# Input x and output laid out by token tile, another order of the first loads, and the second x tile in halves behind weight chunks

**Trace summary.** One profiled execution on the slowest core, in us unless ns is written; L12 is line 12 of the kernel. 1 busy time (PEld: TensorE's weight loads), 2 busy tenths in 40 slices (PEclk: granted clock), 3 DMA queues, 4 the chain that ended last, 5 costly groups with the idle time before them and its releaser, 6 DMA issues.

```text
span 1113.6 us, 19177 instructions; the slowest of 8 cores (1109.8 to 1113.6 us)
## 1 busy us (share of the span) xinstructions
PE 948.4 (85%) x6012; PEld 408.9 (37%) x6112; DVE 910.3 (82%) x1532; ACT 779.1 (70%) x935; POOL 99.5 (9%) x111
## 2 busy tenths in 40 slices
PE   0379999999998978878989989889989999888886
PEld 0035444444444434323433434334334344332222
DVE  0563778989848457999999999999999999978886
ACT  0225435336455237999999999999999999976793
POOL 0022311211345010000000000000000000000000
PEclk9989999999999989989999999999999999999998
DMA  8989883772340012020011020020020020102104
GB/s 208 221 192 168 176 262 100 211 199 83 96 77 1 1 20 39 1 39 1 2 15 24 2 39 2 1 39 1 2 39 2 1 39 1 20 1 77 53 25 151
DMA packets 26978, 73.13 MB, mean 66 GB/s; under 512 B 2176, under 2 KB 2176, under 8 KB 26880
## 3 DMA queue, kind: packets, MB, share of 16 engines
q1 hardware_dynamic: 19392, 48.83, 14.3%
q0 software_dynamic: 7488, 23.07, 12.4%
HBM read 84.47 MB, written 8.39 MB: 83 GB/s over the span
## 4 chain that ended last, share of the span: by engine, by line
PE 54%; ACT 14%; issue 12%; DVE 12%; DMA 5%; SPq 1%; DVEq 0%; ACTq 0%
PE ps L661 14%; PE ps L623 9%; PE ps L568 5%; PE ps L702 4%; PE ps L711 4%; ACT scratch_sb L883 4%; PE ps L574 4%; DMA xT_sb<-modT 4%; ACT scratch_sb L868 4%; PE ps L729 4%; PE ps L690 3%; PE ps L632 3%; PE ps L735 2%; ACT scratch_sb L873 2%; DVE wch_sb L962 1%
## 5 line engine op out<-in xcount | busy, mean ns | idle before, releaser
L883 ACT ACTIVATE scratch_sb<-ps 128x2048 bf16<-128x2048 f32 (+1 forms) x160 | 275.0, 1719 | 37.6 <-PE ps L735 19.5
L623 PE MATMUL ps<-xn_sb,wch_sb 128*128 128x512 bf16 x753 | 180.6, 381 | 25.4 <-DVE scratch_sb L986 9.6
L1112 DVE TENSOR_TENSOR scratch_sb<-scratch_sb 128x2048 bf16<-128x2048 bf16 (+1 forms) x160 | 177.5, 1110 | 4.0 <-ACT scratch_sb L868 3.7
L661 PE MATMUL ps<-xn_sb,scratch_sb 128*128 128x512 bf16 x746 | 171.9, 379 | 1.2
L868 ACT ACTIVATE scratch_sb<-ps 128x1024 bf16<-128x1024 f32 (+1 forms) x160 | 152.1, 950 | 17.7 <-PE ps L711 16.9
L873 ACT ACTIVATE scratch_sb<-scratch_sb 128x1024 bf16<-128x1024 bf16 (+1 forms) x160 | 158.2, 989 | 0.0
L1096 DVE TENSOR_SCALAR scratch_sb<-scratch_sb 128x2048 bf16<-128x2048 bf16 (+1 forms) x160 | 101.3, 633 | 29.2 <-ACT scratch_sb L883 28.5
L623 PEld LDWEIGHTS ps<-xn_sb,wch_sb 128*128 128x128 bf16 x768 | 73.1, 98 | 118.1 <-issue 38.6
L729 PE MATMUL ps<-scratch_sb 64*128 64x512 bf16 (+1 forms) x640 | 91.4, 363 | 20.7 <-ACT scratch_sb L883 20.7
L661 PEld LDWEIGHTS ps<-xn_sb,scratch_sb 128*128 128x128 bf16 x768 | 74.5, 98 | 88.4 <-issue 0.2
L1118 DVE TENSOR_TENSOR scratch_sb<-scratch_sb 128x1024 bf16<-128x1024 bf16 (+1 forms) x160 | 100.5, 628 | 0.3
(11 more groups left out here) (92 smaller groups left out, 1162.6 us busy)
## 6 DMA issues: line engine op xcount, KB each, us to landing
xn_sb<-modT SPq DMA_DIRECT2D x44, 512.0 KB, 5.3
xT_sb<-modT SPq DMA_DIRECT2D x20, 512.0 KB, 14.1
wch_sb<-wB POOLq DMA_DIRECT2D x16, 512.0 KB, 7.8
xT_sb<-xT SPq DMA_DIRECT2D x3, 2048.0 KB, 18.9
scratch_sb<-wA POOLq DMA_DIRECT2D x12, 512.0 KB, 13.8
outT<-xT_sb SPq DMA_DIRECT2D x3, 2048.0 KB, 7.2
wch_sb<-wA POOLq DMA_DIRECT2D x4, 512.0 KB, 12.4
xT_sb<-xT POOLq DMA_DIRECT2D x4, 512.0 KB, 6.2
```

The costliest lines, as they stand in the source:

```text
L623: m = e.matmul(bank(t), lhsT=wch[:, buf, kc, g * 128:(g + 1) * 128], rhs=xn[:, t.tt, kc, :], start=(kc == 0), stop=(kc == 7))
L661: i = e.matmul(ps[:, (4 * k + gi) % 6, :], lhsT=WCH(j)[:, kc, g * 128:(g + 1) * 128], rhs=xn[:, tt, kc, :], start=(kc == 0), stop=(kc == 7))
L883: e.activation(out=Xb[:, u % NX, :, :, c0:TT].rearrange("p a b c -> p (a b) c"), in_=ps[:, 0:4, c0:TT], func=AF.Exp, scale=0.125).then_inc ...
L1112: e.tensor_tensor(out=Xs, in0=Xs, in1=Pb[:, s % 2, None, :, c0s:TT].to_broadcast([128, 2, 2, TT - c0s]), op=ALU.mult).then_inc(s_A, 1)
```

**Old kernel.**

| | before |
|---|---|
| time, median of 3 runs | 1117.87 us |
| profiled execution, its own time | 1115.09 us |
| its span, slowest core (cores: 1109.8 to 1113.6) | 1113.6 us |
| TensorE matmul busy | 948.4 us (85%) |
| VectorE busy | 910.3 us (82%) |
| ScalarE busy | 779.1 us (70%) |
| moved by DMA | 73.13 MB, 66 GB/s over the span |
| read from HBM | 84.47 MB |

**Task.**

```python
def short_conv_layer(x, c, mod_w, mod_b, norm_g, w_in, conv_w, w_out):
    shift, scale, gate = modulation(c, mod_w, mod_b, 3)      # silu(c) @ mod_w + mod_b
    h = modulated_norm(x, norm_g, shift, scale)              # rmsnorm(x, g) * (1 + scale) + shift
    b_gate, c_gate, u, z = jnp.split(h @ w_in, 4, axis=-1)
    y = b_gate * causal_dwconv(c_gate * u, conv_w)
    y = y * jax.nn.silu(z)
    return x + gate[:, None, :] * (y @ w_out)

def reference(x, c, ...):            # x (8, 2048, 1024), c (8, 1024), float32
    x = short_conv_layer(x, c, ...)                          # w_in 1024 x 4096
    kv_shift, kv_scale = modulation(c, kv_mod_w, kv_mod_b, 2)
    k, v = split_heads of modulated_norm(x, ...) @ w_kv
    x = stick_breaking_layer(x, c, k, v, ...)                # 16 heads of 64, blocks of 128 queries
    return rmsnorm(x, final_norm_g)
```

**Modification.** The arrays for x and the output change from [128, 8, S] to [128, NTT, 8, TT], in HBM and in SBUF, so that the 4096 float32 values of one token tile lie in one piece of 16 KB on each partition, where there were 8 pieces of 2 KB at a distance of 8 KB. Every access to xT is rewritten for it, and the host arranges the arrays accordingly.

The first 16 modulation chunks use ten buffers in place of six; the four new ones lie in the xn tiles 1 and 2, whose normalisation now waits until they are reduced. Weight chunk 1 is issued once modulation chunk 6 has landed (before: the first x tile), weight chunk 2 once modulation chunk 13 has (before: 7), and weight chunks 3 and 4 directly after it (before: at step 0). The loads behind steps 0, 1 and 2 (weight chunks 3 and 4, 5, 6 and 7) become weight chunk 5 at step 0 and 6 and 7 at step 1. The second x tile is loaded in two halves of 1 MB, the first when weight chunk 2 has landed, the second when weight chunk 3 has.

```diff
-STAGES = [i % 6 for i in range(30)] + [(6, 7, 4, 5)[i % 4] for i in range(22)] + [8, 9, 6, 7] + [8, 9] * 4
-NSTG = 10
+AHEAD = (0, 1, 2, 3, 4, 5, 8, 9, 10, 11)
+STAGES = [AHEAD[i % 10] for i in range(16)] + [i % 6 for i in range(16, 30)] + [(6, 7, 4, 5)[i % 4] for i in range(22)] + [8, 9, 6, 7] + [8, 9] * 4
+NSTG = 12
 LAST_IN = {b: max(i for i in range(64) if STAGES[i] == b) for b in range(NSTG)}
+AHEAD_IN = {tt: max(i for i in range(16) if STAGES[i] in bs) for tt, bs in ((1, (8, 9)), (2, (10, 11)))}
...
-LOADS = {0: (3, 4), 1: (5,), 2: (6, 7)}
+LOADS = {0: (5,), 1: (6, 7)}
...
-    xT_d = dram("xT", [128, 8, S], "ExternalInput")
+    xT_d = dram("xT", [128, NTT, 8, TT], "ExternalInput")
...
-    out_d = dram("outT", [128, 8, S], "ExternalOutput")
+    out_d = dram("outT", [128, NTT, 8, TT], "ExternalOutput")
...
-        xT = sb("xT_sb", [128, 8, S], F32)
+        xT = sb("xT_sb", [128, NTT, 8, TT], F32)
...
             if b < 4:
-                return xT[:, 2 * b:2 * b + 2, 3 * TT:]
-            tt, b = (3, 0, 1)[(b - 4) // 2], b % 2
+                return xT[:, 3, 2 * b:2 * b + 2, :]
+            tt, b = (3, 0, 1, 2)[(b - 4) // 2], b % 2
...
             load(wA_d, 0, WCH(0), s_w[0])
-            w.wait_ge(s_x[0], 16)
+            w.wait_ge(s_m[buf_of(6)], 16 * nth_of[6])
             load(wA_d, 1, WCH(1), s_w[1])
 
-            w.wait_ge(s_m[buf_of(7)], 16 * nth_of[7])
-            load(wA_d, 2, WCH(2), s_w[2])
+            w.wait_ge(s_m[buf_of(13)], 16 * nth_of[13])
+            for j in (2, 3, 4):
+                load(wA_d, j, WCH(j), s_w[j])
...
             def x_in(t):
-                e.dma_start(out=xT[:, :, tl(t)], in_=xT_d[:, :, tl(t)]).then_inc(s_x[t], 16)
+                e.dma_start(out=xT[:, t], in_=xT_d[:, t]).then_inc(s_x[t], 16)
...
                 if i == 16:
-                    x_in(1)
+                    for h in range(2):
+                        w.wait_ge(s_w[2 + h], 32)
+                        e.dma_start(out=xT[:, 1, 4 * h:4 * h + 4, :], in_=xT_d[:, 1, 4 * h:4 * h + 4, :]).then_inc(s_x[1 + 3 * h], 16)
                     w.wait_ge(s_w[6], 32)
...
                 if freed_at(i) > 0:
                     w.wait_ge(s_red, freed_at(i))
-                elif buf_of(i) >= 6:
+                if i >= 30 and buf_of(i) >= 6:
                     w.wait_ge(s_g[3], 8 if buf_of(i) < 8 else 16)
...
                     if not NORMS[no][1]:
-                        w.wait_ge(s_x[NORMS[no][0]], 64 if NORMS[no][0] == 3 else 16)
+                        w.wait_ge(s_x[4 if no == 1 and c >= 4 else NORMS[no][0]], 64 if NORMS[no][0] == 3 else 16)
...
                     if norm:
-                        if NORMALIZE[k] == 3:
-                            w.wait_ge(s_red, 1 + LAST_IN[5])
+                        w.wait_ge(s_red, 1 + (LAST_IN[5] if NORMALIZE[k] == 3 else AHEAD_IN[NORMALIZE[k]]))
```

More of the change, by code:

```diff
@@ L382, in build_nc @@
         s_c, s_v = sem("s_c"), sem("s_v")
-        s_x = [sem("s_x%d" % t) for t in range(NTT)]
+        s_x = [sem("s_x%d" % t) for t in range(NTT + 1)]
         s_m = [sem("s_modin%d" % k) for k in range(NSTG)]
@@ L460, in pool @@
                     c = 2 * (k - 14)
-                    e.dma_start(out=xT[:, c:c + 2, tl(3)], in_=xT_d[:, c:c + 2, tl(3)]).then_inc(s_x[3], 16)
+                    e.dma_start(out=xT[:, 3, c:c + 2, :], in_=xT_d[:, 3, c:c + 2, :]).then_inc(s_x[3], 16)
                 w.wait_ge(s_sz, k + 1)
@@ L477, in pool @@
                     for c in range(c0, c1):
-                        e.tensor_tensor(out=xn[:, tt, c, :], in0=xT[:, c, tl(tt)], in1=rstd[:, no % 2, :], op=ALU.mult).then_inc(s_nP, 1)
+                        e.tensor_tensor(out=xn[:, tt, c, :], in0=xT[:, tt, c, :], in1=rstd[:, no % 2, :], op=ALU.mult).then_inc(s_nP, 1)
                 if k in (25, 26):
@@ L539, in sync @@
                         w.wait_ge(s_fx, t.at["fx"])
-                        e.dma_start(out=out_d[:, :, tl(t.tt)], in_=xT[:, :, tl(t.tt)]).then_inc(s_res, 16)
+                        e.dma_start(out=out_d[:, t.tt], in_=xT[:, t.tt]).then_inc(s_res, 16)
             for c in range(0, 8, 2):
                 w.wait_ge(s_fx, 24 + c + 2)
-                e.dma_start(out=out_d[:, c:c + 2, tl(3)], in_=xT[:, c:c + 2, tl(3)]).then_inc(s_res, 16)
+                e.dma_start(out=out_d[:, 3, c:c + 2, :], in_=xT[:, 3, c:c + 2, :]).then_inc(s_res, 16)
             w.wait_ge(s_res, 16 * 7)
@@ L773, in squares @@
                         w.wait_ge(s_xa, 8 * tt + c + 1)
-                    e.activation(out=dst[:, c % ring, :], in_=xT[:, c, tl(tt)], func=AF.Square).then_inc(s_sq, 1)
+                    e.activation(out=dst[:, c % ring, :], in_=xT[:, tt, c, :], func=AF.Square).then_inc(s_sq, 1)
             def rsqrt(no, r, src=BG):
@@ L925, in normalize_a @@
                 for c in cs:
-                    e.scalar_tensor_tensor(out=xn[:, tt, c, :], in0=xT[:, c, tl(tt)], scalar=der[:, GMA + c:GMA + c + 1],
+                    e.scalar_tensor_tensor(out=xn[:, tt, c, :], in0=xT[:, tt, c, :], scalar=der[:, GMA + c:GMA + c + 1],
                                            in1=rstd[:, no % 2, :], op0=ALU.mult, op1=ALU.mult).then_inc(s_nA, 1)
@@ L935, in normalize_b @@
                 for c in cs:
-                    e.tensor_tensor(out=xn[:, tt, c, :], in0=xT[:, c, tl(tt)], in1=rstd[:, no % 2, :], op=ALU.mult).then_inc(s_nB, 1)
+                    e.tensor_tensor(out=xn[:, tt, c, :], in0=xT[:, tt, c, :], in1=rstd[:, no % 2, :], op=ALU.mult).then_inc(s_nB, 1)
             def add_a(tt, jo):
@@ L941, in add_a @@
                     w.wait_ge(s_mod, 3)
-                e.scalar_tensor_tensor(out=xT[:, jo, tl(tt)], in0=ps[:, 6, :], scalar=mod[:, 16 + jo:17 + jo],
-                                       in1=xT[:, jo, tl(tt)], op0=ALU.mult, op1=ALU.add).then_inc(s_xa, 1)
+                e.scalar_tensor_tensor(out=xT[:, tt, jo, :], in0=ps[:, 6, :], scalar=mod[:, 16 + jo:17 + jo],
+                                       in1=xT[:, tt, jo, :], op0=ALU.mult, op1=ALU.add).then_inc(s_xa, 1)
             def part(items):
@@ L1000, in add_b @@
                 w.wait_ge(s_mod, 5)
-                e.scalar_tensor_tensor(out=xT[:, jo, tl(tt)], in0=src, scalar=mod[:, 56 + jo:57 + jo], in1=xT[:, jo, tl(tt)],
+                e.scalar_tensor_tensor(out=xT[:, tt, jo, :], in0=src, scalar=mod[:, 56 + jo:57 + jo], in1=xT[:, tt, jo, :],
                                        op0=ALU.mult, op1=ALU.add).then_inc(s_xb, 1)
@@ L1006, in finish_norm @@
                 for c in cs:
-                    e.scalar_tensor_tensor(out=xT[:, c, tl(tt)], in0=xT[:, c, tl(tt)], scalar=vecs[:, 88 + c:89 + c],
+                    e.scalar_tensor_tensor(out=xT[:, tt, c, :], in0=xT[:, tt, c, :], scalar=vecs[:, 88 + c:89 + c],
                                            in1=rstdF[:, tt % 2, :], op0=ALU.mult, op1=ALU.mult).then_inc(s_fx, 1)
@@ L1172 @@
         m = dict(shared)
-        m["xT"] = np.ascontiguousarray(x[b].T.reshape(8, 128, S).transpose(1, 0, 2))
+        m["xT"] = np.ascontiguousarray(x[b].reshape(NTT, TT, 8, 128).transpose(3, 0, 2, 1))
         m["crep"] = np.ascontiguousarray(np.broadcast_to(c[b][None, :], (128, D)))
@@ L1180 @@
         oT = np.asarray(res.results[b]["outT"], np.float32)
-        out[b] = oT.transpose(2, 1, 0).reshape(S, D)
+        out[b] = oT.transpose(1, 3, 2, 0).reshape(S, D)
     return out
```

**Estimate beforehand.** Loads up to the sixteenth modulation chunk bound the start, then TensorE. Fewer bytes ahead (5.7 us), a faster first 31 us (2.5) and longer output rows (half a microsecond) were summed to -8.5 us: 1109 us, range 1101 to 1117.

**After the run.** The kernel now needs 1.2% less time.

| | before | after |
|---|---|---|
| time, median | 1117.03 us (4 runs) | 1102.81 us (1101.31 to 1103.96, 4 runs) |
| ratio to before, 95% interval | | 0.9876 [0.9853, 0.9898] |
| span of the profiled execution, slowest core | 1113.6 us | 1102.3 us |
| first x tile landed, start of its squares (median of 8 cores) | 30.0 us | 16.6 us |
| first bias matmul (median of 8 cores) | 68.8 us | 52.9 us |

The kernel is faster by 1.24%, that is by 0.0124 x 1117 = 13.9 us. Single executions were disturbed by a slower state of one die; the ratios leave them out, so gains are worked out from the ratios.

What follows compares the result with a forecast made beforehand.

Steps and rivals of the forecast that it cites:

- What bounds the front: Kernel start: loads bound it until the sixteenth modulation chunk, taken as 65.7 us; from 71 us TensorE sets the pace.
- The rate of the first loads: First 31 us: 16 KB x rows and ten chunks issued ahead lift 203 GB/s to about 225, worth some 2.5 us.
- The bytes put behind: Before the sixteenth modulation chunk: 13.5 MB in place of about 14.8, 60 us at 225 GB/s, 5.7 us less.
- The four more buffers: First 31 us: ten modulation chunks issued ahead, not six, named with the longer x rows for the same 2.5 us.
- The arrival of the weights: After the modulation chunks: weight chunks 2 to 4 arrive at 66, 74, 83 us, ahead of column groups at 71, 79, 87.
- The way to the other side: Queued weights slow the last two modulation chunks; second x tile and later weights late for column groups 3 to 7: 1123 us.
- The output: End of the kernel: the longer rows of the output save perhaps half a microsecond.

**Why the prediction was right, and where it was short.**

The prediction was 1109 us with a range of 1101 to 1117 and no change over 2%; the kernel took 1102.81 us, ratio 0.9876 [0.9853, 0.9898], in the range, 1.8 us above its lower end, but the gain was 13.9 us where 8.5 were forecast: the path was right, and the size of one term was far off.

**The main cause.** The first x tile, 2 MB, is read from HBM in rows of 16 KB in place of pieces of 2 KB that lie 8 KB apart. It lands at 16.6 us in place of 30.0 us, the modulation chunks behind it come earlier, and the first bias matmul starts at 52.9 us in place of 68.8 us. With the layout alone changed the kernel had ratio 0.9914, 9.6 us of the 13.9; with the layout changed in HBM alone 0.9934, 7.4 us, and in SBUF alone nothing (1.0005). With that one tile read from HBM in its old pieces the changed kernel lost 8 us (0.9948). With the order of the loads alone changed it gained nothing (1.0021); on top of the layout the order gives the other 4 us or so.

**What bounds the front: right.** It was said that the kernel waits for its loads until the sixteenth modulation chunk is there and that TensorE carries the rest on. The landing at 65.7 us that was taken for the sixteenth is the fifteenth's; the sixteenth landed at 67.0 us, under VectorE's work on the one ahead of it, and that changes nothing in the argument. The first bias matmul moved by 15.9 us, the last one of token tile 0 by 15.2, the end by 13.9.

**The rate of the first loads: this step failed, by size.** The long rows were given 2.5 us, with the rate of the first 31 us lifted from 203 to about 225 GB/s. It rose to 253 GB/s. Until the sixteenth chunk landed at 50.8 us the engines held 261 GB/s, 13.3 MB, not the 225 of the sum. The layout alone moved the first bias matmul by 9.5 us, nearly four times the term. The profile of before had shown a sign: a busy share of 0.84 in the first 31 us. The step took the mean rate of before as given, when it was that of the transfers in it. (By the forecast's own numbers 203 to 225 GB/s over 31 us is 3.0 us, not 2.5, and its terms add up to 8.7, not 8.5.)

**The bytes put behind: right in size, wrong in standing alone.** The order of the loads was to put about 1.3 MB behind the modulation chunks; 13.5 MB ahead of the sixteenth chunk were forecast, 13.3 were moved; 5.7 us were forecast for it. Before, the stretch from 51 to 65.7 us moved 232 GB/s and not the 253 of the whole stretch to 71 us that the sum used, 14.5 MB in all and not 14.8, so that about 4.4 us would have been the term. On top of the layout the order moved the first bias matmul by 6.4 us (59.3 to 52.9) and the ratio from 0.9914 to 0.9876, 4.2 us; each ratio is known to about 2 us either way, so that this difference is known to about 3. Without the layout it moved the first bias matmul by 7.7 us and gave all back.

**The four more buffers: their part was not there.** Ten buffers in place of six were named beside the long rows as what lifts the rate. With six buffers the first bias matmul came at 53.1 us in place of 52.9.

**The arrival of the weights: right for two chunks, missed for the third.** Weight chunks 2 to 4 were to land at 66, 74 and 83 us, ahead of their column groups at 71, 79 and 87. Chunks 2 and 3 landed at 59.9 and 67.9 us and their groups began at 63.3 and 71.0; chunk 4 landed at 79.4 us, 0.8 us too late for its group.

**The way to the other side: right as a mechanism, under another layout.** It was said that the second x tile, behind weight chunks, could come late and hold TensorE. In the changed kernel it did not. With the new order and the old layout it did: a half of it took 33.0 us to land, TensorE of the slowest core stood 7.66 us for it, and (medians of 8 cores) a lead of 7.7 us at the first bias matmul was a lag of 2.0 at the last.

**The output: nothing.** Half a microsecond was forecast for its longer rows, from no line of the profile; the end from the last stores on took 7.9 us in place of 7.4.

**What to carry to other kernels.**

Where a kernel starts by waiting for loads, ask of each transfer in which pieces it is read from HBM, and what is in flight beside it, before summing bytes at the mean rate; one tile of 2 MB in the way of the others was worth 8 us here, while the next tile, in the same old pieces, lost next to nothing in the kernel before. A load in small pieces beside another queue's can be slow: 1 MB in packets of 2 KB took 33.0 us beside the weights, and 11.8 us in packets of 8 KB. So put a load behind others only once its pieces are long. And try the parts of a change by themselves: the order was worth nothing alone and about 4 us on top of the layout.

**What the runs showed of the hardware.**

The same 2 MB, moved in equally small packets (2.1 KB in the mean of the queue), landed in 28.0 us when their pieces lay 8 KB apart in HBM and in 19.2 us when they lay one behind the other (medians of 8 cores: 28.0 and 18.6), and an engine moved 16.3 and 18.4 GB/s while it was busy for that queue. Doubling the modulation chunks' pieces from 2 to 4 KB by the SBUF side changed that rate little (16.3 GB/s on the slowest core of both; medians 16.6 and 17.1). The second tile of the kernel before, in the old pieces too, landed in about 14.7 us. Beside GpSimd's weight loads an engine took as many 2 KB pieces of SyncE's queue as pieces of the other (720 and 719 in 22 us), but 206 to 332 where SyncE's were of 8 KB. What in the memory or in the queue makes the place count for the first tile is open: no run told apart the distance of the pieces, the length in which they are read and the way in which they are dealt to the 16 engines. Open too is where, between 105 us and the end, the changed kernel gives back 1.3 of the 15.2 us that it leads by there; the intervals of the ratios are as wide as that.
